# Heads of the first two query chunks taken in turn, and the third chunk's queries projected later

### What does this kernel compute?

```python
z = x @ w_in[l]                                  # (B,S,D_IN_PROJ)
q = apply_rope(heads(z[..., :o0]), cos, sin)     # 8 heads of 64
k = apply_rope(heads(z[..., o0:o1]), cos, sin)
v = heads(z[..., o1:o2])
u_pool = z[..., o2:o3]
gates = jax.nn.sigmoid(z[..., o3:] + b_gate[l])
# each query sees its own block of 256 (causally) and the top 3 past blocks,
# scored by q . mean(k_block)
y_attn = moba_attention(q, k, v) @ w_branch_attn[l]
# trailing means over 2, 4, 8, 16 positions minus the token, a linear map per group
y_pool = multiscale_pool(u_pool, w_pool[l], pool_scale[l]) @ w_branch_pool[l]
mix = (g_attn * y_attn + g_pool * y_pool) @ w_out[l]
x = layer_norm(DEEPNORM_ALPHA * x + mix, ln1_g[l], ln1_b[l])
x = layer_norm(DEEPNORM_ALPHA * x + conv_ffn(x, ...), ln2_g[l], ln2_b[l])
```

### What was edited?

In the list of items, the first two heads of chunk 0 stay in front; then come three times two heads of chunk 0 and one of chunk 1, and then the other five heads of chunk 1. Each head's accumulator bank follows from its place in that order instead of its number. The end of a chunk is the place behind its last item. In the projection strand, the third chunk's first query pair (`rope_pairs(2, (1,))`) comes behind both key pairs and all value tiles of that chunk and two of its pooling tiles; the fourth chunk's value tiles come together, ahead of its key pairs.

```diff
 def attention_items():
+    heads = [(0, 0), (0, 1)]
+    for h in range(3):
+        heads += [(0, 2 * h + 2), (0, 2 * h + 3), (1, h)]
+    heads += [(1, h) for h in range(3, H)]
+    heads += [(c, h) for c in (2, 3) for h in range(H)]
     items = []
-    for c in range(4):
-        for h in range(H):
-            for b in (2 * c, 2 * c + 1):
-                for p in [b] + list(range(b)):
-                    items.append((c, h, b, p))
+    for c, h in heads:
+        for b in (2 * c, 2 * c + 1):
+            for p in [b] + list(range(b)):
+                items.append((c, h, b, p))
     return items
...
+S_LAST = [max(i for i, it in enumerate(ITEMS) if it[0] == c) + 1 for c in range(4)]
+HEADS = list(dict.fromkeys(it[:2] for it in ITEMS))
...
         past.add(("R", 1))
         yield from rope_pairs(2, (0,))
         yield from u_tile(1, 0)
+        yield from v_tile(2, 0)
+        yield from u_tile(1, 1)
+        yield from rope_pairs(2, (2,))
+        yield from u_tile(1, 2)
+        yield from v_tile(2, 1)
+        yield from u_tile(1, 3)
+        yield from v_tile(2, 2)
+        yield from u_tile(2, 0)
+        yield from v_tile(2, 3)
+        yield from u_tile(2, 1)
         while ("A", 0) not in past:
             yield None
         yield from rope_pairs(2, (1,))
-        yield from u_tile(1, 1)
-        yield from rope_pairs(2, (2,))
-        yield from u_tile(1, 2)
+        yield from u_tile(2, 2)
         yield from rope_pairs(2, (3,))
         put("ldrope", 3)
-        yield from u_tile(1, 3)
         defer(2, "gs", 2)
-        yield from v_tile(2, 0)
-        for g in range(3):
-            yield from u_tile(2, g)
-            yield from v_tile(2, g + 1)
         yield from u_tile(2, 3)
         yield from v_tile(3, 0)
         yield from u_tile(3, 0)
+        yield from v_tile(3, 1)
+        yield from v_tile(3, 2)
+        yield from u_tile(3, 1)
+        yield from v_tile(3, 3)
+        yield from u_tile(3, 2)
         rows(2)
         yield 2
         yield from rope_pairs(3, (0,))
-        yield from u_tile(3, 1)
-        yield from v_tile(3, 1)
+        yield from u_tile(3, 3)
         yield from rope_pairs(3, (2,))
-        yield from u_tile(3, 2)
-        yield from v_tile(3, 2)
-        yield from u_tile(3, 3)
-        yield from v_tile(3, 3)
         wm_load()
...
-                take(("acc", c, h), 3 + h % 2)
+                take(("acc", c, h), 3 + HEADS.index((c, h)) % 2)
...
-            if i + 1 < len(ITEMS) and ITEMS[i + 1][0] != c:
+            if i + 1 == S_LAST[c]:
                 past.add(("A", c))
```

More of the change, by code:

```diff
@@ L644, in bcast @@
         return bass.AP(ap.tensor, ap.offset, [list(ap.ap[0])] + [list(d) for d in dims])
-    n_chunk = [sum(it[0] <= c for it in ITEMS) for c in range(4)]
     def fir_after(c, g):
@@ L787, in tensor @@
                 c, h, b, p = ITEMS[i]
-                acc, pt, oc = ps[3 + h % 2], PT[i % 6], (b % 2) * 256
+                acc, pt, oc = ps[bank[("acc", c, h)]], PT[i % 6], (b % 2) * 256
                 ends = block_ends(i)
@@ L1123, in vector @@
                 n = nACC[("acc", c, h)]
-                acc = ps[3 + h % 2]
+                acc = ps[bank[("acc", c, h)]]
                 lo, oo = (64, 0) if h % 2 == 0 else (0, 64)
@@ L1367, in gpsimd @@
                 k, = a
-                at.wait_ge(s_done, n_chunk[2 + k])
+                at.wait_ge(s_done, S_LAST[2 + k])
                 if k == 0:
@@ L1415, in sync @@
                 if c == 2 and not key:
-                    at.wait_ge(s_done, n_chunk[0])
+                    at.wait_ge(s_done, S_LAST[0])
                 elif c == 3 and not key:
-                    at.wait_ge(s_done, n_chunk[1])
+                    at.wait_ge(s_done, S_LAST[1])
                 for hh in range(4):
@@ L1435, in sync @@
                 at.wait_ge(rows_kept, c - 1)
-                at.wait_ge(s_done, n_chunk[c - 2])
+                at.wait_ge(s_done, S_LAST[c - 2])
                 for h in range(H):
```

### What does the profiler show before the change?

The page is one execution under the profiler, slowest core; times in us unless marked ns, Lnnn a source line. Parts: engine busy times, 40 slices in busy tenths (PEclk is TensorE's granted clock), DMA queues, the critical chain, the costliest instruction groups (busy, mean ns, idle before and its releaser), DMA issues.

```text
span 957.9 us, 16207 instructions; the slowest of 8 cores (953.3 to 957.9 us)
## 1 busy us (share of the span) xinstructions
PE 922.4 (96%) x4917; PEld 474.8 (50%) x5014; DVE 583.5 (61%) x1071; ACT 449.7 (47%) x831; POOL 205.6 (21%) x226
## 2 busy tenths in 40 slices
PE   3998999999999999999999999999999999999996
PEld 1454555666666654444444444444444444444443
DVE  6849756654433343665478878762866666664756
ACT  2274777677777742446435455650004455553000
POOL 5634745311121122555111111010000000000000
PEclk9999999999999999999999999999999999999999
DMA  9973100531412247574466763696426444540221
GB/s 143 178 136 56 38 21 25 95 62 37 77 35 50 48 121 138 144 175 113 128 127 142 166 127 75 163 196 107 154 78 157 78 86 67 89 66 1 99 100 66
DMA packets 31108, 94.91 MB, mean 99 GB/s; under 512 B 4896, under 2 KB 8352, under 8 KB 30256
## 3 DMA queue, kind: packets, MB, share of 16 engines
q0 software_dynamic: 12832, 52.70, 32.9%
q1 hardware_dynamic: 18192, 41.17, 13.2%
HBM read 125.11 MB, written 16.78 MB: 148 GB/s over the span
## 4 chain that ended last, share of the span: by engine, by line
PE 91%; DMA 3%; DVE 2%; issue 2%; ACT 1%; POOL 1%; DVEq 0%; ACTq 0%; POOLq 0%
PE ps L860 29%; PE ps L880 16%; PE ps L819 11%; PE ps L840 6%; PE ps L711 5%; PE ps L778 3%; PE ps L825 3%; PE ps L830 3%; PE ps L806 2%; PE ps L783 2%; PE ps L733 2%; PE ps L807 2%; PE ps L722 2%; DMA wqk<-wqk 2%; DMA wgu<-wgu 1%
## 5 line engine op out<-in xcount | busy, mean ns | idle before, releaser
L860 PE MATMUL ps<-x1T,wgu 128*128 128x512 bf16 x1378 | 308.8, 379 | 3.6 <-DMA wgu<-wgu 1.2
L860 PEld LDWEIGHTS ps<-x1T,wgu 128*128 128x128 bf16 x1408 | 137.4, 98 | 168.1 <-issue 3.6
L957 ACT ACTIVATE PT<-ps 128x512 bf16<-128x512 f32 (+1 forms) x288 | 153.7, 572 | 80.7 <-PE ps L783 55.5
L819 PE MATMUL ps<-xT,wm 128*128 128x512 bf16 x494 | 124.0, 379 | 1.0
L1002 ACT ACTIVATE abuf<-ps 128x512 f32<-128x512 f32 x88 | 52.6, 598 | 139.6 <-PE ps L860 134.4
L1215 DVE SCALAR_TENSOR_TENSOR cbuf<-abuf,small,cbuf 128x512 f32<-128x512 f32 x88 | 66.0, 750 | 84.8 <-ACT cbuf L1005 84.5
L1394 POOL DMA_DIRECT2D wgu<-wgu x44 | 23.7, 539 | 338.9 <-PE ps L860 338.9
L880 PE MATMUL ps<-wdb,hT 128*128 128x512 bf16 (+1 forms) x358 | 80.3, 372 | 0.4
L778 PE MATMUL ps<-q,k 72*128 72x256 bf16 x288 | 78.9, 274 | 1.1 <-ACT PT L957 0.8
L880 PE MATMUL ps<-wda,hT 128*128 128x512 bf16 (+1 forms) x354 | 79.4, 372 | 0.4
L1365 POOL TENSOR_TENSOR mix<-m,m 128x512 bf16<-128x512 f32 x32 | 41.4, 1293 | 175.9 <-DVE m L1156 175.9
(11 more groups left out here) (150 smaller groups left out, 1206.2 us busy)
## 6 DMA issues: line engine op xcount, KB each, us to landing
wgu<-wgu POOLq DMA_DIRECT2D x44, 512.0 KB, 5.9
wm<-wm POOLq DMA_DIRECT2D x16, 768.0 KB, 9.0
xres<-x SPq DMA_DIRECT2D x16, 512.0 KB, 6.7
x1s<-row SPq DMA_DIRECT2D x16, 512.0 KB, 3.3
row<-x1s SPq DMA_DIRECT2D x16, 512.0 KB, 4.5
out<-row SPq DMA_DIRECT2D x32, 256.0 KB, 2.0
wda<-wd POOLq DMA_DIRECT2D x5, 512.0 KB, 9.2
wdb<-wd POOLq DMA_DIRECT2D x3, 768.0 KB, 20.7
```

The source lines that it names most:

```text
L819: m = e.matmul(out[:, :], wm[w][:, 8 * q + dt, :], xc[c][:, dt, :], start=dt == 0, stop=dt == 7)
L860: m = e.matmul(out[:, :], wgu[n % 3][:, k, dt, :], x1T[half][:, dt, c * 512:(c + 1) * 512], start=dt == 0, stop=dt == 7)
L957: e.activation(out=PT[i % 6][:, 0:n], in_=ps[i % 2][:, 0:n], func=AF.Exp, scale=0.125).then_inc(exp_done, 1)
```

### How long did it take before?

| what | value |
|---|---|
| measured time, median of 3 | 957.52 us |
| the profiled execution's own time | 959.49 us |
| span of its slowest core, core 2 (all: 953.3 to 957.9) | 957.9 us |
| TensorE matmuls busy | 922.4 us (96%) |
| VectorE busy | 583.5 us (61%) |
| ScalarE busy | 449.7 us (47%) |
| GpSimd busy | 205.6 us (21%) |
| share of the chain that ended last: TensorE, DMA, VectorE | 91%, 3%, 2% |
| granted TensorE clock, mean: core 2, core 1 | 0.994, 0.999 |

### What happened to the run time?

New time over old: 1.0092, so slower.

The changed kernel took 966.97 us (median; ratio to the kernel before 1.0092, 95% interval 1.0081 to 1.0102), so it is slower by 0.9%, about 9 us. In some executions the cores of one die run at a lower granted clock and the time is longer; the ratios leave these out, and the medians given here lie within 0.4 us of those without them. The cores' spans are 962.5 to 965.4 us, before 953.3 to 957.9.

What follows compares the result with a forecast made beforehand. TensorE, busy 96% of the span, was taken to bound the kernel. Of 6.1 us to be had, 6.1 - 1.3 - 1.0 = 3.8 us were to come off, giving 953.7 us, range 950.8 to 957.2.

Steps and rivals of the forecast that it cites:

- the order of projections keeps TensorE fed until the first chunk's queries may be overwritten: In the projection strand: the new order gives TensorE work until those queries may be overwritten; no size of its own.
- a gain of 6.1 us: Between 70 and 95 us: 4.4 us of TensorE's waits for undivided accumulators plus about 1.7 us of lowered clock.
- 1.3 us for waits for accumulators that stay: Two of three heads in a triple still leave three items for the division; 1 to 1.5 us left for waits.
- 1.0 us for a short end of attention without projection: Attention strand ends some 20 units late; about five items run alone, the 0.54 us exponential exceeding TensorE's part: about 1 us.
- the mechanism that the prediction named for the slower side: Pooling tiles closer, VectorE waits in order for GpSimd's additions, TensorE for both, clock falls: 961 us; slower 0.09.
- 1.7 us for a granted clock that fell to 0.69 behind a long wait: Behind the longest wait, clock 0.69 at 90 to 95 us and 0.97 at 85 to 90 us: about 1.7 us to gain.

### Why was the prediction wrong?

**Outcome against forecast.** The forecast was 953.7 us, faster by 0.4%; the kernel took 966.97, slower by 0.9%.

**The main cause.** With heads of both chunks taken in turn, under the new projection order, TensorE waits 5.7 us for exponentials that stand behind a burst of other work on ScalarE; before the change that was 0.8 us. For each pair of key tiles of the third and fourth chunk ScalarE sums four key blocks in one go, about 2.3 us. There are two score banks, so no further item can start while their exponentials stand behind a burst, and with two items in a row there is one projection step less to fill the time. TensorE waited 1.69, 1.79 and 1.98 us in the three worst places. In the old order the bursts came where projection stands between the items, three of the four beside rotation tiles, which ScalarE doesn't evict. In the new one two stand right behind a pooling tile's eviction with two items in a row, and a third meets items that have no projection beside them. Given out singly, one sum behind each exponential, the same sums let the changed kernel take 961.2 us: 5.5 of the 9 us. The same edit on the kernel before gave nothing (958.9 against 957.6 us), so it is a cost of the change.

**What each half of the change does.** With the new projection order alone, heads as before, the kernel took 959.6 us: the bursts cost four waits of at most 0.75 us, because each has either a pooling eviction in front or items in a row, and not both. The heads in turn bring first-chunk items to the first two bursts; the planner prices these lower than a projection step and so sometimes places two in a row, and there the waits grow from 0.66 to 1.69 and 1.79 us. How much the heads in turn cost without the new projection order is not shown, since no run has them alone.

**The step that failed.** The prediction said that the order of projections keeps TensorE fed until the first chunk's queries may be overwritten, and its sum had a gain of 6.1 us less 1.3 us for waits for accumulators that stay and 1.0 us for a short end of attention without projection. TensorE was not kept fed: between 45 and 205 us it waited 13.1 us instead of 5.6, 7.5 us of them by 109 us (before 4.4). The prediction looked at VectorE as the engine that might fall behind. ScalarE had one term only, its exponential of 0.54 us where items run alone; the bursts of sums in the same queue, which decide, were not in the sum at all.

**What was right in kind, and what was mis-sized.** VectorE did get time for its divisions: waits for an accumulator fell from 4.4 to 1.9 us, against 1 to 1.5 us forecast to stay. The rest of that gain was taken by VectorE's other work: 3.7 us of waits for masked items came new. Two of these (1.12 and 0.98 us) stand behind pooling subtractions that wait for GpSimd (5.19 us once, at 72 to 77 us). That is the mechanism that the prediction named for the slower side, with 961 us, but in the waits it is the smaller part of the loss. The third (1.61 us) stands behind a masking that lasted 1.35 us instead of 0.27. About five items did run without projection beside them, as forecast, but the 1 us allowed for it was too small: with the third burst in that stretch, TensorE waited 0.29 + 1.98 us for exponentials.

**The clock.** The forecast counted on getting back 1.7 us for a granted clock that fell to 0.69 behind a long wait. In the kernel before five of the eight cores show such a fall there (0.89 from 85 to 100 us); the other three had the same waits and a clock of 1.00. The changed kernel has new waits, and five of its cores show a fall between 100 and 200 us; on the slowest the clock is 0.86 from 110 to 120 us, behind a wait of 1.79 us. So the term was not given back. But the loss is not the clock's either: the cores whose clock stayed at 1.00 from 70 to 200 us have spans of 953.3 to 954.2 us before and of 962.5 to 963.3 us after.

**What stays open.** With the sums given out singly the kernel is still 3.5 us slower than before. Its waits in the stretch are 8.9 us against 5.6, the surplus mostly VectorE's (7.2 against 4.8). Two attempts at it failed: moving the pooling subtraction one tile later only turned waits for masked items into waits for accumulators, and lower prices for the items, which removed the stretch without projection, made it slower by 4 us. So this part is located in the waits, but no run isolates its cause.

### What carries over to other kernels?

When a schedule is rearranged to relieve one engine, follow every other engine's queue through the new order: short work that was harmless beside one kind of neighbour can become the wait that ends last behind another. A burst of small operations in front of a double-buffered consumer (here the scores with their two banks) can be dealt out one by one between the consumer's items at no cost in arithmetic, but try it on the old order too, since there it may have nothing to give. A planner that alternates two strands by fixed prices decides by small differences (3.6 against 4) whether items come in pairs, so a change of order is also a change of all the phases behind it.

### What did the runs show of the hardware?

An operation on VectorE whose two inputs both lie in SBUF lasted longer here when GpSimd was in the middle of an addition. Timeline of the changed kernel, VectorE and GpSimd:

```profile
177.09 0.27 DVE L1129 TENSOR_TENSOR PT<-PT,tri 128x256 bf16<-128x256 bf16 x1
...
182.76 1.26 POOL L1334 TENSOR_TENSOR qst<-t,t 128x512 bf16<-128x512 f32 x1 [7.31 <-DVE t L1077]
183.12 1.00 DVE L1086 TENSOR_TENSOR kmbd<-km,small 128x8 bf16<-128x8 f32 x2
183.99 1.26 POOL L1336 TENSOR_TENSOR qst<-t,t 128x512 bf16<-128x512 f32 x1
184.04 1.35 DVE L1129 TENSOR_TENSOR PT<-PT,tri 128x256 bf16<-128x256 bf16 x1
```

The masking takes 0.27 us with GpSimd idle and 1.35 us when it starts just behind the start of GpSimd's addition (184.04 and 183.99 us); it ends at 185.39 us, right after that addition does at 185.25, and TensorE waited 1.61 us for it. A transposition from SBUF to SBUF, which has one input, took 0.70 us at 137.51 us beside an addition of 1.05 us from 137.30, as it did elsewhere (0.705 us in the mean). The Trainium skill, page "SBUF — State Buffer", section "SBUF: two separate sides", says that VectorE and GpSimd share a pair of ports, that an operation of VectorE with two SBUF inputs and a GpSimd operation that reads SBUF exclude each other for a whole instruction, and that the one that starts second blocks. The trace agrees: 1.35 against 0.27 us for the same operation.
